# Second mixer of a two-block kernel: the output branch's matmuls, some POOL splits and several VectorE and ScalarE steps in another order

## The chip, the cores and the metric

The kernel is one program on one core of one Trainium2 chip. The metric is the device time of one execution in microseconds, as the median of several runs. Engines are named as the profile names them: PE (TensorE matmul), PEld (its weight loads), DVE (VectorE), ACT (ScalarE), POOL (GpSimd), SP (SyncE).

## The reference

Two transformer blocks run one after the other on `x` (1 x 512 x 1024, float32). The change lies in the second block's mixer, and there in three pieces: the mLSTM heads, the output branch `b_r` and the gating of the GLA heads.

```python
a_qk, a_v, a_o, a_gates, b_q, b_k, b_v, b_r, b_lr = jnp.split(hn @ w_in, idx, axis=-1)
h_fw = mlstm_chunkwise(q_a, k_a, v_a, i_fw, log_sigmoid(f_fw))          # 4 heads, dk 64, dv 128
h_bw = flip(mlstm_chunkwise(flip(q_a), flip(k_a), flip(v_a), flip(i_bw), flip(log_sigmoid(f_bw))))
y_a = sigmoid(a_o) * head_rms_norm(h_fw + h_bw, mlstm_norm)
o_fw, o_bw = gla_chunkwise(...), flip(gla_chunkwise(...flipped...))     # 4 heads, dk 64, dv 128
y_b = silu(b_r) * head_rms_norm(o_fw + o_bw, gla_norm)
mix = concatenate([y_a, y_b], axis=-1) @ w_out
x = x + rms_norm(mix, norm_mix_post)
```

## The kernel before, in words

All activations stay in SBUF, transposed (features on partitions, 512 tokens on the free axis). Every weight matrix arrives in units of 128x1024 float32 (`UNITS`, a table of names and places) through a ring of six slots: SP loads a unit into `RAW`, POOL splits it (`split`, L435) into a rounded high part `WH` (L442, TENSOR_SCALAR) and a low part `WL` (L445, TENSOR_TENSOR), PE multiplies high by high, low by high and high by low (`mm3`, L533 to L535), and `s_used` frees the slot. Each engine runs a list written out by hand; semaphores are the only ties between lists, and nothing is reordered at run time. So a wait on one engine holds everything that is written behind it there.

The part around the change, in order of time:

- **Level steps** (`level_steps(1, ...)`, 790 to 817 us): the second pair of GLA heads. Between its steps PE computes the output branch's units `br` 0 and 1 in halves (L533 to L535, `GH`,`GL`), into PSUM banks 4 and 5.
- **Recurrence** (817 to 866 us): a loop over n = 0..16, four heads h of four 128-token blocks j each, n = 4h + j. PE computes the scores of step n (`lstm_scores`, two 512-column matmuls, L1130 and L1131), perhaps a third of an output-gate unit (`output_gate`, units `br` 2 and 3 into bank 7), perhaps the broadcast of the next head's stabilisers (`stabilisers`, L1057), then the weighted product of step n-1 (`lstm_mix`, ten 129-column matmuls, L1148; called mix n-1 below) and, from n = 11 on, a transpose of one GLA head (`turn_output`, L1182). ACT computes the exponential weights of step n (L1766 off the diagonal, L1771 on it, from `MASKED`). DVE multiplies scores by weights (`weighted`, L2429), which releases the mix. After each head ACT copies the eight sums from PSUM to `NUM` (L1784), DVE forms reciprocal denominators (`state_out`: L2450, L2453, L2455), ACT scales one direction (`scaled_states`, L1741) and DVE adds the other (`state_sum`, L2461, four instructions).
- **GLA gating**, in the same loop: DVE squares and sums `YB` (`head_squares`, L2393 and L2394) into `BSS`, ACT takes the root (L1794, L1795; between two table loads), DVE the reciprocal (L2518), POOL multiplies `YB` (L514, four instructions), PE transposes, DVE gates (`yb_gated`, L2483). The output branch is read from PSUM by DVE (`gate_read`, L2357) and becomes silu on ACT (heads 0 and 1, L1753) or x(1+tanh(x/2)) by ACT and DVE (heads 2 and 3: L1791, and `gate_product`, L2477).
- **Output projection** (`wo2`, from 866 us): four units at a time, k block by k block; the last four k blocks need the mLSTM heads, which DVE finishes under the first ones.

POOL's list in the recurrence, beside weight splits: `masked(h)` (L479) adds the causal mask to head h's stabilisers, which ACT's L1771 waits for; then the high and low parts of the keys and queries of heads 2 and 3 (L495 to L507); the four `YB` multiplies; and the low parts of the gated heads (L518).

Of the kernel before, what the change touches and what calls it, by code (L numbers as in the profile page):

```python
# [104 lines left out]
def build(nc, dram, out):  # L105

    ctx = ExitStack()
    with ctx:
# [259 lines left out]
        TBANK = (7, 0, 1, 7, 4, 5, 6, 7)  # L368
# [65 lines left out]
        def _(pool):  # L434
# [48 lines left out]

            masked(0)
# [3 lines left out]
            pool.wait_ge(s_split, UNITS["wo2"][0] + 4)  # L488
            for e, (own, far) in enumerate(((UPPER, LOWER), (LOWER, UPPER))):
                done = 6 * e  # L490
                if e:
                    pool.wait_ge(s_pk, done)
                    masked(1)
                    pool.wait_ge(s_masked, 2)
                nc.gpsimd.tensor_scalar(KS[1][own, e, :], AK[own, 1, :], 1.0, 1.0, ALU.mult, ALU.mult).then_inc(s_pk, 1)  # L495
                pool.wait_ge(s_pk, done + 1)
                nc.gpsimd.tensor_tensor(KS[1][far, e, :], AK[own, 1, :], KS[1][own, e, :].bitcast(F32), ALU.subtract
                                        ).then_inc(s_pk, 1)
                pool.wait_ge(s_pk, done + 2)
                nc.gpsimd.tensor_scalar(QD[1][e][own], AQ[own, 1, :], 1.0, 1.0, ALU.mult, ALU.mult).then_inc(s_pk, 1)  # L500
                pool.wait_ge(s_pk, done + 3)
                nc.gpsimd.tensor_scalar(QD[1][e][far], AQ[own, 1, :], 1.0, 1.0, ALU.mult, ALU.mult).then_inc(s_pk, 1)
                pool.wait_ge(s_pk, done + 4)
                nc.gpsimd.tensor_tensor(QZ[1][e][own], AQ[own, 1, :], QD[1][e][own].bitcast(F32), ALU.subtract
                                        ).then_inc(s_pk, 1)
                pool.wait_ge(s_pk, done + 5)
                nc.gpsimd.memset(QZ[1][e][far].bitcast(F32), 0.0).then_inc(s_pk, 1)  # L507
# [2256 lines left out]
```

## Time and profile before

| | before |
|---|---|
| median of 3 runs | 1283.74 us (1283.4 to 1284.9) |
| the profiled execution, its own time | 1284.93 us |
| its span | 1283.0 us |
| PE busy | 1262.9 us (98%) |
| POOL, DVE, ACT busy | 768.1, 694.4, 410.2 us |
| mean granted clock of PE | 0.998 |

PE is busy nearly throughout, so a row counts only where it makes PE wait or run slower. "Idle before, and its releaser" in a row is the time for which that engine stood still ahead of the instruction, and the instruction of another engine that let it go on.

### The profile page before, as it was taken

The page shows a single profiled execution, that of the slowest core. Times are in us where ns is not written, and L with a number is a line of the kernel's source. Part 1 is how long each engine was busy: PE and PEld are TensorE (multiplying, and loading weights), DVE is VectorE, ACT ScalarE, POOL GpSimd, SP SyncE. Part 2 cuts the span into 40 slices and gives each one's busy share as a digit, 9 for nine tenths or more (in the row PEclk, how much of TensorE's full clock was granted, in tenths as well). Part 3 has the DMA queues.
Part 4 walks back from the last instruction along what each step waited for, and adds up shares of the span by engine and source line. Part 5 has one row for each costly group of instructions (what it writes and reads, how often), then busy time and mean ns, then how long its engine had stood idle before and what let it go on. Part 6 is the DMA issues. An engine that isn't in the chain of part 4 may idle for free.

```text
span 1283.0 us, 16588 instructions
## 1 busy us (share of the span) xinstructions
PE 1262.9 (98%) x6648; PEld 1042.3 (81%) x6648; DVE 694.4 (54%) x922; ACT 410.2 (32%) x740; POOL 768.1 (60%) x457
## 2 busy tenths in 40 slices
PE   8999999999999999999999999989999999999998
PEld 6888877888888888888888788778988888888886
DVE  5443564867544442122466879685777764447003
ACT  4333474322211111002346356583532221110002
POOL 6854533576666656768665545553369676666660
PEclk9999999999999999999999999999999999999999
DMA  7222211333233323323333222102132333222331
GB/s 289 82 66 83 82 51 50 99 99 99 99 99 99 91 69 116 97 95 125 101 99 98 67 67 81 51 17 71 62 132 99 99 99 99 97 92 95 96 98 66
DMA packets 34241, 117.88 MB, mean 92 GB/s; under 512 B 3812, under 2 KB 4388, under 8 KB 34036
## 3 DMA queue, kind: packets, MB, share of 16 engines
q1 hardware_dynamic: 32832, 114.51, 27.8%
q10 hardware_dynamic: 1332, 2.31, 0.5%
q8 instruction: 53, 0.87, 0.3%
q14 instruction: 24, 0.20, 0.0%
HBM read 114.71 MB, written 2.10 MB: 91 GB/s over the span
## 4 chain that ended last, share of the span: by engine, by line
PE 91%; DVE 4%; ACT 2%; POOL 1%; issue 1%; DMA 0%; DVEq 0%; SPq 0%; POOLq 0%; ACTq 0%
PE PS L533 28%; PE PS L535 28%; PE PS L534 28%; PE PS L753 1%; PE PS L1033 1%; PE PS L730 1%; DVE AL L1904 1%; PE PS L741 1%; PE PS L565 1%; PE PS L566 1%; PE PS L570 1%; DVE ACC L1914 1%; PE PS L620 1%; DVE TMP L2351 1%; DMA X<-in_x 0%
## 5 line engine op out<-in xcount | busy, mean ns | idle before, releaser
L445 POOL TENSOR_TENSOR WL<-RAW,WH 128x1024 fp32r<-128x1024 f32 (+1 forms) x207 | 488.6, 2360 | 17.3
L442 POOL TENSOR_SCALAR WH<-RAW 128x1024 fp32r<-128x1024 f32 (+1 forms) x207 | 224.0, 1082 | 402.0 <-DMA RAW<-in_w 359.9
L533 PE MATMUL PS<-AH,WH 128*128 128x512 f32 x896 | 351.6, 392 | 2.6 <-DVE AL L1904 2.6
L535 PE MATMUL PS<-AH,WL 128*128 128x512 f32 x896 | 348.8, 389 | 0.0
L534 PE MATMUL PS<-AL,WH 128*128 128x512 f32 x896 | 348.7, 389 | 0.0
L533 PEld LDWEIGHTS PS<-AH,WH 128*128 128x128 f32 x896 | 168.2, 188 | 41.3 <-issue 3.2
L535 PEld LDWEIGHTS PS<-AH,WL 128*128 128x128 f32 x896 | 168.2, 188 | 35.2
L534 PEld LDWEIGHTS PS<-AL,WH 128*128 128x128 f32 x896 | 168.3, 188 | 34.6 <-issue 0.5
L1478 ACT ACTIVATE TMP<-PAD,PRM 128x512 f32<-128x512 f32 x44 | 36.0, 819 | 120.0 <-DVE PAD L2159 120.0
L533 PE MATMUL PS<-SH,WH 128*128 128x512 f32 x176 | 68.5, 389 | 0.0
L534 PE MATMUL PS<-SL,WH 128*128 128x512 f32 x176 | 68.5, 389 | 0.0
L535 PE MATMUL PS<-SH,WL 128*128 128x512 f32 x176 | 68.5, 389 | 0.0
L533 PE MATMUL PS<-WH,SH 128*128 128x512 f32 x176 | 68.5, 389 | 0.0
L534 PE MATMUL PS<-WL,SH 128*128 128x512 f32 x176 | 68.5, 389 | 0.0
L535 PE MATMUL PS<-WH,SL 128*128 128x512 f32 x176 | 68.5, 389 | 0.0
L1483 ACT ACTIVATE SH<-TMP 128x512 fp32r<-128x512 f32 x44 | 27.9, 634 | 122.1 <-DVE TMP L2174 122.1
L2165 DVE SCALAR_TENSOR_TENSOR TMP<-PAD,PRM,TMP 128x512 f32<-128x512 f32 x44 | 46.9, 1066 | 36.7 <-ACT TMP L1478 36.7
L2174 DVE TENSOR_TENSOR TMP<-TMP 128x512 f32<-128x512 f32 x44 | 59.6, 1354 | 7.0 <-ACT TMP L1481 2.8
L2154 DVE TENSOR_TENSOR TMP<-PS,RS 128x512 f32<-128x512 f32 x44 | 30.2, 687 | 57.0 <-PE PS L535 57.0
L1481 ACT ACTIVATE TMP<-TMP 128x512 f32<-128x512 f32 x44 | 27.9, 635 | 97.3 <-DVE TMP L2168 97.3
L2177 DVE TENSOR_TENSOR SL<-TMP,SH 128x512 fp32r<-128x512 f32 x44 | 40.4, 917 | 30.8 <-ACT SH L1483 30.8
L533 PE MATMUL PS<-YH,WH 128*128 128x512 f32 (+1 forms) x144 | 55.0, 382 | 0.9 <-issue 0.5
(381 smaller groups left out, 2108.0 us busy)
## 6 DMA issues: line engine op xcount, KB each, us to landing
RAW<-in_w SPq DMA_DIRECT2D x185, 512.0 KB, 3.6
RAW<-in_w SPq DMA_DIRECT2D x16, 384.0 KB, 3.0
RAW<-in_w SPq DMA_DIRECT2D x16, 320.0 KB, 2.8
X<-in_x SPq DMA_DIRECT2D x4, 512.0 KB, 6.7
BT<-in_bias SPq DMA_DIRECT2D x1, 2048.0 KB, 8.2
out<-FX SPq DMA_DIRECT2D x4, 256.0 KB, 2.1
out<-FX ACTq DMA_DIRECT2D x4, 256.0 KB, 2.1
PIN<-in_p ACTq DMA_DIRECT2D x1, 512.0 KB, 3.3
```

Source lines behind the costliest of these rows:

```text
L442: nc.gpsimd.tensor_scalar(WH[:, slot, 0:width], RAW[:, slot, 0:width], 1.0, 1.0, ALU.mult, ALU.mult).then_inc(s_hi, 1)
L445: nc.gpsimd.tensor_tensor(WL[:, slot, 0:width], RAW[:, slot, 0:width], WH[:, slot, 0:width].bitcast(F32), ALU.subtract).then_inc(s_split, 1)
L533: nc.tensor.matmul(o, lh, rh, start=start, stop=False)
L534: nc.tensor.matmul(o, lh, rl, start=False, stop=False)
L535: return nc.tensor.matmul(o, ll, rh, start=False, stop=stop)
L1478: A(TMP[:, j, :], PAD[:, j, 0:T], ACT.Identity, bias=prm_at("fcb" + sfx, 0, i, 2, j), scale=prm_at("fcw" + sfx, 0, i, 2, j)).then_inc(S["t ...
L1481: A(TMP[:, j, :], TMP[:, j, :], func).then_inc(S["act"].sem, 1)
L1483: A(at(SH, i, j, 2), TMP[:, 2 + j, :], ACT.Copy).then_inc(S["sh"].sem, 1)
L2154: V_.tensor_tensor(TMP[:, 2 + j, :], pb[2 * ((2 * i + j) % FB) + 1], RS[:], ALU.mult).then_inc(S["up"].sem, 1)
L2165: V_.scalar_tensor_tensor(t, PAD[:, j, 1:T + 1], prm_at("fcw" + sfx, FC, i, 2, j), t, ALU.mult, ALU.add).then_inc(S["ta"].sem, 1)
L2174: V_.tensor_tensor(TMP[:, 2 + j, :], TMP[:, j, :], TMP[:, 2 + j, :], ALU.mult).then_inc(S["h"].sem, 1)
L2177: V_.tensor_tensor(at(SL, i, j, 2), TMP[:, 2 + j, :], at(SH, i, j, 2).bitcast(F32), ALU.subtract).then_inc(S["sl"].sem, 1)
```

## The change

The same instructions run on PE, POOL and ACT, in another order; DVE's list also keeps all its work. Part by part:

1. **PE.** `output_gate` computes `br` 2 and 3 in quarters (6 matmuls) at n = 1, 2, 4, 5 and 7, 8, 9, 10; before, in thirds (9, 9 and 6) at n = 0, 1, 2 and 7, 8, 9. In the level steps the units `br` 0 and 1 are now issued as two quarters where a half was issued, by a new `quarter_unit`; the list of matmuls there is the same as before. Two transposes use other banks (`TBANK`), with their waits.
2. **POOL.** `masked(0)` no longer waits behind the split of `wo2` unit 2, which follows it; `masked(1)` comes after the first keys instead of after the first keys and queries; the split of `wo2` unit 3 moves from behind `masked(0)` to between the `YB` multiplies and `masked(3)`.
3. **ACT.** Head 1's output gate takes the tanh route, at n = 2; the tanh of heads 2 and 3 moves from n = 5, 11 to n = 7, 12. The weights of steps 13 and 15 are computed one step earlier, at n = 12 and 14, the former ahead of the copy to `NUM`. The two roots cover 4 and 12 columns instead of 8 and 8.
4. **DVE.** The squares of GLA heads 0 and 1 leave the level steps and stand between the two `gate_read`s; `gate_read` of 2 and 3 moves from n = 3, 10 to n = 6, 11 (behind `weighted`); `gate_product` to n = 4, 9, 13; `state_sum(0)` from n = 7 to 8, its squares to n = 9, its opening gate to n = 10; `state_sum(2)` from n = 15 to behind the loop, after the last `weighted`.

```diff
-            split_range(UNITS["ffn"][0] + 3, UNITS["wo2"][0] + 3)
+            split_range(UNITS["ffn"][0] + 3, UNITS["wo2"][0] + 2)
...
+            pool.wait_ge(s_split, UNITS["wo2"][0] + 2)
             masked(0)
-            split_range(UNITS["wo2"][0] + 3, UNITS["wo2"][0] + 4)
+            split(UNITS["wo2"][0] + 2)
...
+            key_parts(0, UPPER, LOWER)
+            masked(1)
+            pool.wait_ge(s_masked, 2)
+            query_parts(0, UPPER, LOWER)
+            key_parts(1, LOWER, UPPER)
+            query_parts(1, LOWER, UPPER)
             masked(2)
             pool.wait_ge(s_bsr, 1)
             for h in range(H2):
                 y = YB[:, h, :].rearrange("p (i c) -> p i c", i=NT)
                 r = BSS[:, NT * h:NT * h + NT].rearrange("p (i o) -> p i o", o=1).to_broadcast([P, NT, DV])
                 nc.gpsimd.tensor_tensor(y, y, r, ALU.mult).then_inc(s_ybr, 1)
+            split(UNITS["wo2"][0] + 3)
             masked(3)
...
+            def quarter_unit(u, o, quarter):
+                if quarter == 0:
+                    ready(u)
+                ks = range(2 * quarter, 2 * quarter + 2)
+                ins = col_tiles(u, ks, ks, o, GH, GL, start=(quarter == 0), stop=(quarter == 3))
+                if quarter == 3:
+                    ins.then_inc(s_used, 1)
...
+            GATES = {1: ((2, 0),), 2: ((2, 1),), 4: ((2, 2),), 5: ((2, 3),),
+                     7: ((3, 0),), 8: ((3, 1),), 9: ((3, 2),), 10: ((3, 3),)}
...
-                if n < 3:
-                    output_gate(n)
-                if 7 <= n < 10:
-                    output_gate(n - 4)
+                for m, quarter in GATES.get(n, ()):
+                    output_gate(m, quarter)
...
+                if n < NT * H2 and n not in (13, 15):
+                    weights(n)
+                if n in (12, 14):
+                    weights(n + 1)
...
-                if n in (5, 11):
-                    m = 2 if n == 5 else 3
+                if n in (2, 7, 12):
+                    m = (n + 3) // 5
                     act.wait_ge(s_brr, m + 1)
-                    A(TANH[m - 2][:], BR[:, m, :], ACT.Tanh, scale=0.5).then_inc(s_br, 1)
+                    A(TANH[m % 2][:], BR[:, m, :], ACT.Tanh, scale=0.5).then_inc(s_br, 1)
...
-                if n in (3, 10):
-                    gate_read(2 if n == 3 else 3)
                 if n:
                     weighted(n - 1)
+                    if n in (6, 11):
+                        gate_read(n // 5 + 1)
                     if n % NT == 1 and n > NT:
                         state_out(n // NT - 1)
-                    if n in (7, 11, 15):
-                        if n < 2 * NT:
-                            dve.wait_ge(s_ms2, 2 * NT)
-                        state_sum(n // NT - 1)
-                        if n < 2 * NT:
-                            state_squares(0)
-                            state_opened(0)
+                    if n in (8, 11):
+                        state_sum(n // 8 + n // 11 - 1)
+                    if n == 9:
+                        state_squares(0)
+                    if n == 10:
+                        state_opened(0)
...
-                if n in (6, 12):
-                    gate_product(2 if n == 6 else 3)
+                if n in (4, 9, 13):
+                    gate_product((n + 2) // 5)
...
+            state_sum(H2 - 2)
             state_out(H2 - 1)
```

How the lists stand at three places. **DVE at n = 8 to 10**, before (the reciprocal of the GLA sums, `weighted(8)`, `state_out(1)`, the read of gate 3, `weighted(9)`):

```order
L2518 RECIPROCAL COL<-COL 128x16 [waits s_gn]
L2429 SCALAR_TENSOR_TENSOR WT<-PS,WT 128x512 [waits s_w,s_ms2]
L2429 SCALAR_TENSOR_TENSOR WT<-PS,WT 128x128 [waits s_w]
L2450 SCALAR_TENSOR_TENSOR COL<-NUM 128x8 [waits s_num]
L2453 TENSOR_TENSOR COL<-COL 128x4 [waits s_vc]
L2453 TENSOR_TENSOR COL<-COL 128x4
L2455 RECIPROCAL COL<-COL 128x8 [waits s_vc]
L2357 TENSOR_TENSOR BR<-PS,RS 128x512 [waits s_used]
L2429 SCALAR_TENSOR_TENSOR WT<-PS,WT 128x384 [waits s_w,s_ms2]
L2429 SCALAR_TENSOR_TENSOR WT<-PS,WT 128x256 [waits s_w]
```

and now:

```order
L2443 SCALAR_TENSOR_TENSOR WT<-PS,WT 128x512 [waits s_w,s_ms2]
L2443 SCALAR_TENSOR_TENSOR WT<-PS,WT 128x128 [waits s_w]
L2464 SCALAR_TENSOR_TENSOR COL<-NUM 128x8 [waits s_num]
L2467 TENSOR_TENSOR COL<-COL 128x4 [waits s_vc]
L2467 TENSOR_TENSOR COL<-COL 128x4
L2469 RECIPROCAL COL<-COL 128x8 [waits s_vc]
L2407 TENSOR_TENSOR TMP<-YM 128x512
L2408 TENSOR_REDUCE COL<-TMP 128x4 [waits s_vc]
L2491 SCALAR_TENSOR_TENSOR BR<-TANH_107,BR 128x512 [waits s_br]
L2443 SCALAR_TENSOR_TENSOR WT<-PS,WT 128x384 [waits s_w,s_ms2,s_vc]
L2443 SCALAR_TENSOR_TENSOR WT<-PS,WT 128x256 [waits s_w]
```

The squares of mLSTM head 0 (L2407, L2408) and the gate product of head 2 (L2491) stand ahead of `weighted(9)`, where the read of gate 3 stood.

**POOL from `masked(2)` to the low parts of the gated heads**, before:

```order
L479 TENSOR_TENSOR MASKED_119<-TMP,NEG 128x1024 [waits s_bcc,s_pk]
L514 TENSOR_TENSOR YB<-YB,COL 128x512 [waits s_bsr]
L514 TENSOR_TENSOR YB<-YB,COL 128x512 x3
L479 TENSOR_TENSOR MASKED_120<-STB,NEG 128x1024 [waits s_bcc]
L518 TENSOR_TENSOR YL<-BR,YH 128x512 [waits s_y2h] x4
```

and now:

```order
L478 TENSOR_TENSOR MASKED_119<-TMP,NEG 128x1024 [waits s_bcc,s_pk]
L518 TENSOR_TENSOR YB<-YB,COL 128x512 [waits s_bsr]
L518 TENSOR_TENSOR YB<-YB,COL 128x512 x3
L442 TENSOR_SCALAR WH<-RAW 128x1024 [waits s_raw2,s_used]
L445 TENSOR_TENSOR WL<-RAW,WH 128x1024 [waits s_hi]
L478 TENSOR_TENSOR MASKED_120<-STB,NEG 128x1024 [waits s_bcc]
L523 TENSOR_TENSOR YL<-BR,YH 128x512 [waits s_y2h] x4
```

One split (two instructions) now stands between the multiplies and `masked(3)`.

**DVE at the end of the loop**, before (`state_sum(2)`, the gating of head 3, `weighted(15)`, `state_out(3)`):

```order
L2461 SCALAR_TENSOR_TENSOR YM<-NUM,COL,TMP 128x128 [waits s_hst]
L2461 SCALAR_TENSOR_TENSOR YM<-NUM,COL,TMP 128x128 x3
L2483 SCALAR_TENSOR_TENSOR BR<-PS,PRM,BR 128x512 [waits s_br,s_y2t,s_hf]
L2429 SCALAR_TENSOR_TENSOR WT<-PS,WT 128x128 [waits s_w,s_ms2]
L2429 SCALAR_TENSOR_TENSOR WT<-PS,WT 128x512 [waits s_w]
L2441 SCALAR_TENSOR_TENSOR COL<-PS,COL 128x3 [waits s_mo]
```

and now:

```order
L2497 SCALAR_TENSOR_TENSOR BR<-PS,PRM,BR 128x512 [waits s_br,s_y2t]
L2443 SCALAR_TENSOR_TENSOR WT<-PS,WT 128x128 [waits s_w,s_ms2]
L2443 SCALAR_TENSOR_TENSOR WT<-PS,WT 128x512 [waits s_w]
L2475 SCALAR_TENSOR_TENSOR YM<-NUM,COL,TMP 128x128 [waits s_hst]
L2475 SCALAR_TENSOR_TENSOR YM<-NUM,COL,TMP 128x128 x3
L2455 SCALAR_TENSOR_TENSOR COL<-PS,COL 128x3 [waits s_mo,s_hf]
```

The four additions of `state_sum(2)` have gone from ahead of the last two `weighted` instructions to behind them.

## Rows read from the trace of the kernel before

**Rows 1.** The page: busy time by engine, and the chain that ended last, by engine
```profile
PE 1262.9 (98%) x6648; PEld 1042.3 (81%) x6648; DVE 694.4 (54%) x922; ACT 410.2 (32%) x740; POOL 768.1 (60%) x457
PE 91%; DVE 4%; ACT 2%; POOL 1%; issue 1%; DMA 0%; DVEq 0%; SPq 0%; POOLq 0%; ACTq 0%
```

**Rows 2.** Waits of PE, 800 to 900 us: total, times, longest
```profile
PE PS L1148 <- DVE WT L2429: 4.6, 5, 2.2
PE PS L533 <- ACT YB L1610: 0.8, 1, 0.8
```

**Rows 3.** Timeline of PE in the recurrence: start, length, instruction, [idle before it]
```profile
833.22 1.38 PE L1148 MATMUL PS<-VA,WT 128*128 128x129 f32 x10 [1.15 <-DVE WT L2429]
...
843.51 1.76 PE L1148 MATMUL PS<-VA,WT 128*128 128x129 f32 x10 [0.47 <-DVE WT L2429]
...
849.74 1.38 PE L1148 MATMUL PS<-VA,WT 128*128 128x129 f32 x10 [0.42 <-DVE WT L2429]
...
853.74 1.76 PE L1148 MATMUL PS<-VA,WT 128*128 128x129 f32 x10
...
864.15 2.29 PE L1148 MATMUL PS<-VA,WT 128*128 128x129 f32 x10 [2.18 <-DVE WT L2429]
866.10 0.78 PE L533 MATMUL PS<-YH,WH 128*128 128x512 f32 x1
...
868.73 0.39 PE L533 MATMUL PS<-YH,WH 128*128 128x512 f32 x1
868.97 0.39 PE L534 MATMUL PS<-YL,WH 128*128 128x512 f32 x1
```

**Rows 4.** Stretches of 2 us: length, PE busy (instructions), granted clock, DMA share, GB/s
```profile
864.00:866.00 2.00, 1.74 (x9) 0.80 0.00 0
866.00:868.00 2.00, 2.00 (x8) 0.50 0.01 4
```

**Rows 5.** Timeline of DVE in the recurrence
```profile
835.64 1.67 DVE L2477 SCALAR_TENSOR_TENSOR BR<-TANH,BR 128x512 f32<-128x512 f32 x1
...
846.49 0.87 DVE L2450 SCALAR_TENSOR_TENSOR COL<-NUM 128x8 f32<-128x8 f32 x1 [1.46 <-ACT NUM L1784]
847.39 1.04 DVE L2453 TENSOR_TENSOR COL<-COL 128x4 f32<-128x4 f32 x2
...
849.14 1.68 DVE L2429 SCALAR_TENSOR_TENSOR WT<-PS,WT 128x384 f32<-128x384 f32 x4
...
854.20 0.68 DVE L2477 SCALAR_TENSOR_TENSOR BR<-TANH,BR 128x512 f32<-128x512 f32 x1
...
860.97 2.15 DVE L2461 SCALAR_TENSOR_TENSOR YM<-NUM,COL,TMP 128x128 f32<-128x128 f32 x4 [0.51 <-ACT TMP L1741]
...
876.90 0.75 DVE L2489 SCALAR_TENSOR_TENSOR YL<-PS,PRM,YH 128x512 fp32r<-128x512 f32 x1 [0.69 <-ACT YH L1722]
```

**Rows 6.** Timeline of POOL in the recurrence
```profile
819.87 1.06 POOL L442 TENSOR_SCALAR WH<-RAW 128x1024 fp32r<-128x1024 f32 x1
821.01 2.40 POOL L445 TENSOR_TENSOR WL<-RAW,WH 128x1024 fp32r<-128x1024 f32 x1
...
835.49 1.27 POOL L504 TENSOR_TENSOR QZ<-AQ,QD 64x512 fp32r<-64x512 f32 x1
...
844.29 4.04 POOL L514 TENSOR_TENSOR YB<-YB,COL 128x512 f32<-128x512 f32 x4 [4.02 <-DVE COL L2518]
850.05 2.38 POOL L479 TENSOR_TENSOR MASKED<-STB,NEG 128x1024 f32<-128x1024 f32 x1 [1.72 <-ACT STB L1732]
```

**Rows 7.** The same two engines in the last feed-forward, 1005 to 1008 us
```profile
1005.51 2.77 DVE L2168 SCALAR_TENSOR_TENSOR TMP<-PAD,PRM,TMP 128x512 f32<-128x512 f32 x1
...
1005.02 2.71 POOL L445 TENSOR_TENSOR WL<-RAW,WH 128x1024 fp32r<-128x1024 f32 x1
```

**Rows 8.** Timeline of ACT: the wait for `masked(1)`, and head 1's copy to `NUM`
```profile
831.97 0.70 ACT L1771 ACTIVATE WT<-MASKED,COL 128x128 f32<-128x128 f32 x2 [3.24 <-POOL MASKED L479]
...
845.30 1.16 ACT L1784 ACTIVATE NUM<-PS 128x387 f32<-128x387 f32 x3 [0.97 <-PE PS L1148]
```

More of the change, by code:

```diff
@@ L482, in masked, with key_parts @@
                                         ).then_inc(s_masked, 1)
+            def key_parts(e, own, far):
+                nc.gpsimd.tensor_scalar(KS[1][own, e, :], AK[own, 1, :], 1.0, 1.0, ALU.mult, ALU.mult).then_inc(s_pk, 1)
+                pool.wait_ge(s_pk, 6 * e + 1)
+                nc.gpsimd.tensor_tensor(KS[1][far, e, :], AK[own, 1, :], KS[1][own, e, :].bitcast(F32), ALU.subtract
+                                        ).then_inc(s_pk, 1)
+                pool.wait_ge(s_pk, 6 * e + 2)
@@ L484, in _ @@
+            pool.wait_ge(s_split, UNITS["wo2"][0] + 2)
             masked(0)
-            split_range(UNITS["wo2"][0] + 3, UNITS["wo2"][0] + 4)
+            split(UNITS["wo2"][0] + 2)
             pool.wait_ge(s_aqk, 4)
             pool.wait_ge(s_gs, 2 * NT)
[L488 to L507, printed above, removed]
@@ L1750, in _ @@
             heads_out(1)
[L1751 to L1753 removed]
+            act.wait_ge(s_brr, 1)
+            A(BR[:, 0, :], BR[:, 0, :], ACT.Silu).then_inc(s_br, 1)
             A(COL[:, 247:248], EPS_C, ACT.Exp)
[L1755 to L1774 removed]
@@ new lines, in weights @@
+            def weights(n):
+                h, j = divmod(n, NT)
+                if j == 0:
+                    act.wait_ge(s_bcc, 2 * h + 2)
+                if n >= 3:
+                    act.wait_ge(s_mo, n - 2)
+                for d in range(2):
+                    c = CG[:, j, d, h + H2 * d:h + H2 * d + 1]
+                    off = slice((j + 1) * P, T) if d == 0 else slice(0, j * P)
+                    if off.stop > off.start:
+                        A(WT[:, n % 3, d, off], STAB[h % 2][:, d, off], ACT.Exp, bias=c)
+                if j == 0:
+                    act.wait_ge(s_masked, h + 1)
+                for d in range(2):
+                    c = CG[:, j, d, h + H2 * d:h + H2 * d + 1]
+                    A(WT[:, n % 3, d, tokens(j)], MASKED[h % 2][:, d, tokens(j)], ACT.Exp, bias=c
+                      ).then_inc(s_w, 1)
+                if j == 2 and h < H2 - 1:
+                    stabilisers_copied(h + 1)
@@ L2406, in _ @@
                     score_low()
-                if n >= NT + 2:
-                    link(head_squares(YB, n - NT - 2, BSS, ACC[:]))
             dve.wait_ge(s_gb, 2 * NT)
-            for m in range(2):
-                gate_read(m)
+            gate_read(0)
+            for h in range(2):
+                link(head_squares(YB, h, BSS, ACC[:]))
+            gate_read(1)
             def gated(h):
```

76 lines of the change are left out of this document (29 added, 47 removed).

## The prediction

> **What bounds the kernel now.** The page comes first: PE is busy 98% of the span and 91% of the chain that ended last [rows 1]. The change adds and removes no matmul, so it can only take away time in which PE stands still or runs slowly, or add such time. PE's waits between 800 and 900 us are therefore read next: 4.6 us in five waits for DVE's `weighted` before a mix (L1148), and 0.8 us for the copy of `YB` [rows 2]. PE's timeline shows where: before mix 4 (1.15), mix 7 (0.47), mix 9 (0.42) and mix 15 (2.18) [rows 3]. After the last one PE is also slow. Mix 15 takes 1.95 us to the next matmul (864.15 to 866.10) where 1.05 is usual, and the first six matmuls of `wo2` take 2.63 us (866.10 to 868.73), while the matmuls after them follow each other at 0.23 to 0.24 us [rows 3]. The granted clock says why: 0.80 between 864 and 866 and 0.50 from there to 868 [rows 4], and the matmuls at 868.73 are back to full speed [rows 3], so PE ran at 1.2 in place of 2.4 GHz from about 865.2 to 868.6. The clock fell some 3 us after the wait of 2.18 us had begun. In all, some 8 us of waits and slow matmuls lie in the recurrence. A gain above 0.2% (2.6 us), about the least that a measurement of this kernel can tell from no change, needs a third of them.
>
> **What takes DVE's time.** `weighted` is late each time, so DVE's rows decide. A DVE instruction that reads two SBUF tensors stands until the POOL instruction under way has ended. L2477 began at 835.64 and took 1.67 us, POOL's L504 ended at 836.76, and L2477 ended 0.55 later [rows 5, 6]; without POOL beside it the same instruction takes 0.68 [rows 5]. The tiny L2450 (8 columns) took 0.87, to the end of the third `YB` multiply, and the pair L2453 took 1.04, to the end of the fourth [rows 5, 6]. In the feed-forward, L2168 took 2.77 and ended 0.55 after a POOL low part [rows 7]. `weighted` reads one operand from PSUM and isn't held: at 849.14 four instructions took 1.68 in spite of nothing to spare [rows 5]. The Trainium skill (SBUF — State Buffer, section "SBUF: two separate sides") states this as a rule: the port pair shared by VectorE and GpSimd is an exclusive lock for a whole instruction, and the loser is fully blocked. It speaks against this change, and the trace agrees: all four waits just read end with the POOL instruction.
>
> **The change, part by part.** Times are those of the profiled execution; E is the moment when mix 11's last matmul ends, 855.5 before (853.74 + 1.76 [rows 3]).
>
> *Level steps and head of the loop: nothing of their own.* The matmuls of `br` 0 and 1 stay as they are. Mix 0 now has 6 gate matmuls ahead of it, not 18, and waits for its weights: they come 0.57 earlier (one silu less), at 822.2, and PE is ready at 820.5. PE's idle time grows by some 1.7 there, but the 12 matmuls are worth more further on. `masked(1)` ends 3.7 us earlier (at 828.2 for 831.9), because the first head's three query steps and their low part no longer precede it, so ACT's 3.24 [rows 8] and PE's 1.15 go. Counting 0.55 for a pair of scores, 1.03 for a mix, 1.38 for six gate matmuls and 0.45 for stabilisers, PE reaches mix 7 at 841.7, 1.8 earlier than at 843.51, with six gate matmuls still to come at n = 9 and six at n = 10. It would be ready for mix 9 at 847.7.
>
> *Mixes 9 to 11: +2.6.* ACT's tanh, two table loads and roots end at 841.3; DVE's `state_sum(0)` has ended by then, so POOL's `YB` multiplies start at 841.6 instead of 844.29 and last 4.04 [rows 6], to 845.65. The split of `wo2` unit 3 comes right behind them: 1.06 for the high part and 2.40 for the low part (as in the split at 819.87 [rows 6]), to 849.2; then `masked(3)`, 2.38 [rows 6], to 851.7. POOL reads SBUF without a break from 841.6 to 851.7. In this stretch DVE has four steps with two SBUF inputs ahead of `weighted(9)`: L2450, the pair L2453, the squares of head 0 and the gate product of head 2. `NUM` is complete at 844.9 (ACT copies it in 1.16 [rows 8] behind the weights of step 8, whose table load sets them). Each step gets its turn at a boundary between POOL instructions: 845.65, 846.8, 849.2 and 851.7. With the gate product's 0.55 behind the last, `weighted(9)` starts at 852.7 and mix 9 at 853.3. If the first three catch one boundary earlier each, `weighted(9)` starts at 850.4 and mix 9 at 850.9. Before, mix 9 was at 849.74 [rows 3]. To mix 11 DVE then has the opening gate 0.68, `weighted` 0.9, the read of gate 3 0.65, four additions 1.1 and `weighted`: mix 11 starts 3.8 later, at 857.1, in the first case. In the second the opening gate waits for `masked(3)` too, and it starts at 856.25. E becomes 858.5 or 857.6, against 855.5: +3.0 or +2.1. I take the middle, +2.6.
>
> *From E to mix 15: -1.65.* Before, 8.65 (855.5 to 864.15). `state_sum(2)` (2.15, and 0.51 of waiting before it [rows 5]) leaves DVE's path, the gate product of head 3 (0.68) enters it. Now the path is: copy to `NUM` 1.2, `state_out` 0.6, gate product 0.65, three readings of the turned heads at 0.72, two `weighted` at 0.85, and 0.35 to the first half of the last, with 0.3 of gaps: 7.0. The weights of steps 13 and 15, computed a step early, keep ACT off this path; POOL is idle there until its first low part.
>
> *The clock after mix 15: -2.15.* PE's last idle times are under 1 us, so the clock stays up: 0.9 of mix 15 and 1.26 of the six matmuls (2.63 less 6 at 0.228) come back.
>
> *A new long idle time before mix 9: +0.85.* PE is ready at 847.7 and waits 3.2 to 5.6 us, longer than the 2.18 after which the clock fell. At least nothing (the clock stays), at most half of the 3.4 us that it was down [rows 4], 1.7. No row decides; I take the middle.
>
> *`state_sum(2)` behind `weighted(15)`: +0.4.* It meets POOL's low parts of the gated heads, as the four additions at 860.97 did (2.15 for 1.1 [rows 5]), and delays the mLSTM gating by up to 1.7 us. The block of `wo2` that first needs a gated mLSTM head had 1.5 us to spare (its low part ended at 877.65 [rows 5], the block began at 879.1), and loses 1.3 of these as PE no longer runs slowly. Bounds 0 and 0.85, middle 0.4. If that cover were gone as a whole, it would cost 1.7.
>
> *POOL's split of unit 3* must be done by mix 15 + 1.1, and is by 849.2. SP's loads of the next units wait for `br` 2 and 3, which end 8 us and 3 us later than before; the unit in `br` 2's slot is split only at 879.
>
> Sum: 2.6 - 1.65 - 2.15 + 0.85 + 0.4 = +0.05, on a profiled execution of 1284.93 us. The median of the runs is 1283.74, 1.2 below it; the forecast is **1283.8 us, no change that can be measured**. Its own range: -0.8 for the early boundaries with no clock loss and no late wait, less another 1.65 for the two middles (-1.7 in all), to +1.7 with all three at their upper ends: 1282.0 to 1285.5.
>
> **The rivals.**
>
> *A, faster.* DVE isn't held in the stretch, since its steps happen to fall between POOL's or tiny and tensor-scalar forms take no lock. For it: the PSUM forms pass freely. Against it: three kinds of step are seen held [rows 5], one of them 8 columns wide. Then `weighted(9)` starts at 849.0 and mix 9 at 849.6, mix 11 ends at 854.8 (-0.7), and the idle time is too short for the clock: -0.7 - 1.65 - 2.15 = -4.5, so 1279.2.
>
> *B, slower.* The clock falls in the idle time before mix 9 and doesn't return while the recurrence lasts, since mixes of 129 columns and short waits follow, not the dense matmuls under which it rose at 868.6 [rows 4]. Price: 0.8 more for each of 7 mixes, 0.4 for each of 5 pairs of scores, 0.3 for each of 4 transposes, 8.8, of which DVE's waits hide 1.9: +6.9 in place of +0.85, so 1289.9. For it: at 865.2 it fell under just such a mix. Against it: between 817 and 862 nothing but such work kept it at 1.00. It decides if the granted clock is still 0.5 at 858 us.
>
> *C, nothing is different.* The lists differ on all four engines, so this is excluded, except in the level steps, where it holds.
>
> *D, the late wait grows.* If the mLSTM gating also loses to POOL's low part of head 3, the first three blocks no longer hide it: +1.3 more than the forecast, 1285.1. It lies inside the range.
>
> **How the numbers follow.** The forecast has 0.56 with D; A has 0.27 (its half-way forms, with one or two of the four steps free, lie between 1279 and 1282); B has 0.08 whole, and 0.04 for a clock that is down for longer than 3.4 us but rises before `wo2`. 0.05 is left for a forecast at its lower end with a gain at the head that I count at nothing. That gives faster by over 0.2% 0.31, within 0.2% 0.57, slower 0.12. The range goes from A's 1279.2 to the forecast's upper end with part of B, 1286.8, and leaves out B whole and half of A's scatter.
>
> **What would show it.** Right: POOL without a gap from about 841.6 to 851.7; the squares of head 0 and the gate product on DVE far longer than 0.7, each ending 0.55 after a POOL instruction; PE idle for 3 us or more before mix 9; mix 15 1 us later than before or thereabouts, in 1.05 us; and the first `wo2` matmuls at 0.23. Wrong: `weighted(9)` before 849.5, or an idle time before mix 9 under 1.5 us; then the term of +2.6 falls. A granted clock of 0.5 beyond 858 is B.

## The result, and the profile after

The changed kernel takes 1287.81 us (median of 7 runs, 1287.05 to 1288.7), the kernel before 1283.93 us in the same session (7 runs): ratio 1.0027, 95% interval 1.0017 to 1.0037. By the ratio it is slower by 3.5 us; the two medians differ by 3.9. The forecast was no change, 1283.8 us, and the time lies above the range (1279.2 to 1286.8) too. The profiled execution has a span of 1286.0 us (before 1283.0), with a mean granted clock of 0.997.

The page's busy times and its chain by engine, against [rows 1]:

```profile
PE 1264.3 (98%) x6648; PEld 1044.7 (81%) x6648; DVE 702.6 (55%) x923; ACT 408.9 (32%) x740; POOL 769.0 (60%) x457
PE 91%; DVE 6%; ACT 2%; issue 1%; DMA 0%; POOL 0%; DVEq 0%; SPq 0%; ACTq 0%
```

PE's work is the same and takes 1.4 us more, which is slow clock, as its matmul count hasn't changed. DVE is busy for 8.2 us more, with one instruction more (0.7 us, the gate product that head 1's tanh route needs). Only 2.2 us of this lie between 820 and 900 us (54.7 for 52.4), and 3.9 lie before 770 us, where the lists are the same; so the total isn't the reading to go by, and the rows of the held instructions below are. PE's waits from 812 to 900 us, against [rows 2]:

```profile
PE PS L1164 <- DVE WT L2443: 7.3, 3, 4.7
PE PS L538 <- DVE YL L2503: 0.8, 1, 0.8
PE PS L538 <- ACT YB L1619: 0.2, 1, 0.2
```

Five waits for `weighted` became three, but they are 2.7 us longer together. PE's timeline, against [rows 3]: mix 0 and the scores after it, mixes 9, 10, 11 and 13, mixes 14 and 15 in one row, the first block of `wo2`, and the late wait.

```profile
822.68 1.45 PE L1164 MATMUL PS<-VA,WT 128*128 128x129 f32 x10 [1.79 <-DVE WT L2443]
823.79 0.77 PE L1146 MATMUL PS<-QD,KS 128*128 128x512 f32 x1
...
854.30 2.33 PE L1164 MATMUL PS<-VA,WT 128*128 128x129 f32 x10 [4.65 <-DVE WT L2443]
857.28 1.60 PE L1164 MATMUL PS<-VA,WT 128*128 128x129 f32 x10
859.62 1.28 PE L1164 MATMUL PS<-VA,WT 128*128 128x129 f32 x10
...
864.67 1.38 PE L1164 MATMUL PS<-VA,WT 128*128 128x129 f32 x10 [0.85 <-DVE WT L2443]
866.80 2.49 PE L1164 MATMUL PS<-VA,WT 128*128 128x129 f32 x20
869.05 0.48 PE L538 MATMUL PS<-YH,WH 128*128 128x512 f32 x1
...
882.00 0.50 PE L538 MATMUL PS<-YH,WH 128*128 128x512 f32 x1 [0.85 <-DVE YL L2503]
```

Mix 9 comes 4.6 us later than before, mix 11 5.9, and the last mixes run without a wait ahead of them: E, the end of mix 11, is 860.9, and from there to mix 15 (867.85, the second half of the row at 866.80) it takes 6.95 us. The stretches of PE (length, busy, granted clock, DMA share, GB/s), against [rows 4]:

```profile
820.00:823.00 3.00, 1.21 (x7) 1.00 0.00 0
823.00:826.00 3.00, 3.00 (x15) 0.63 0.01 3
826.00:829.00 3.00, 3.00 (x18) 0.80 0.00 0
850.00:853.00 3.00, 0.00 (x0) 1.00 0.59 175
853.00:856.00 3.00, 1.70 (x9) 0.75 0.02 5
856.00:859.00 3.00, 3.00 (x18) 0.68 0.01 3
859.00:862.00 3.00, 3.00 (x25) 1.00 0.00 0
...
866.00:868.00 2.00, 2.00 (x18) 1.00 0.00 0
```

The clock fell twice in this execution, after the idle time before mix 0 and after the one before mix 9, and no longer after mix 15. DVE and POOL around the long wait, against [rows 5, 6]; DVE first (squares of head 0, gate product of head 2, `weighted(9)`, and `state_sum(2)` at the end):

```profile
848.12 2.78 DVE L2407 TENSOR_TENSOR TMP<-YM 128x512 f32<-128x512 f32 x1
...
851.53 2.12 DVE L2491 SCALAR_TENSOR_TENSOR BR<-TANH,BR 128x512 f32<-128x512 f32 x1
853.68 0.89 DVE L2443 SCALAR_TENSOR_TENSOR WT<-PS,WT 128x384 f32<-128x384 f32 x2
...
867.99 3.52 DVE L2475 SCALAR_TENSOR_TENSOR YM<-NUM,COL,TMP 128x128 f32<-128x128 f32 x4
```

```profile
842.83 4.04 POOL L518 TENSOR_TENSOR YB<-YB,COL 128x512 f32<-128x512 f32 x4 [2.30 <-DVE COL L2531]
846.83 1.04 POOL L442 TENSOR_SCALAR WH<-RAW 128x1024 fp32r<-128x1024 f32 x1
847.96 2.39 POOL L445 TENSOR_TENSOR WL<-RAW,WH 128x1024 fp32r<-128x1024 f32 x1
850.30 2.79 POOL L478 TENSOR_TENSOR MASKED<-STB,NEG 128x1024 f32<-128x1024 f32 x1
```

The split's low part ends at 850.35 and the squares at 850.90; `masked(3)` ends at 853.09 and the gate product at 853.65. Both end 0.55 after a POOL instruction, and each takes 3 to 4 times the 0.68 that it needs [rows 5]. Only then does `weighted(9)` start.

### The profile page after: what moved, and what is told of

It is laid out like the page before. It is cut to its first block, busy times and chain, and to the rows that moved or that the text cites. A ratio compares the mean times of both kernels' runs of the same rounds, so it can differ in the third digit from the quotient of the medians.

```text
span 1286.0 us, 16591 instructions
## 1 busy us (share of the span) xinstructions
PE 1264.3 (98%) x6648; PEld 1044.7 (81%) x6648; DVE 702.6 (55%) x923; ACT 408.9 (32%) x740; POOL 769.0 (60%) x457
## 3 DMA queue, kind: packets, MB, share of 16 engines
q10 hardware_dynamic: 1332, 2.31, 0.5%
## 4 chain that ended last, share of the span: by engine, by line
PE 91%; DVE 6%; ACT 2%; issue 1%; DMA 0%; POOL 0%; DVEq 0%; SPq 0%; ACTq 0%
PE PS L538 28%; PE PS L540 27%; PE PS L539 27%; PE PS L1164 1%; PE PS L758 1%; PE PS L1038 1%; PE PS L735 1%; DVE AL L1918 1%; PE PS L746 1%; PE PS L570 1%; PE PS L571 1%; PE PS L575 1%; DVE ACC L1928 1%; PE PS L625 1%; DVE TMP L2365 1%
```

## The experiments

The theory for the loss: POOL reads SBUF without a break for 10 us, DVE's steps with two SBUF inputs stand behind it, and PE's idle time that follows also costs clock. The rivals: DVE's own new list, or PE's new spread of the gate work, is at fault; and, later, that clock rows of one execution say nothing of the median. All ratios are to the kernel before, run on the same chip in the same session; 0.0010 is 1.3 us, and the change stands at 1.0027. An interval reaches some 1.2 us to either side, so where two experiments differ by less than that, the medians are given as well: the executions of the kernel before fall into two parts (experiment 11), and a ratio depends on how many of each part its session has.

**1. Both of POOL's splits back at their old places** (the changed kernel; unit 2 ahead of `masked(0)`, unit 3 behind it; `masked(1)` stays early).

```diff
-            split_range(UNITS["ffn"][0] + 3, UNITS["wo2"][0] + 2)
+            split_range(UNITS["ffn"][0] + 3, UNITS["wo2"][0] + 3)
...
             masked(0)
-            split(UNITS["wo2"][0] + 2)
+            split(UNITS["wo2"][0] + 3)
...
-            split(UNITS["wo2"][0] + 3)
             masked(3)
```

> The changed kernel with its two POOL splits put back: wo2 unit 2 ahead of masked(0), unit 3 right behind masked(0), none between the YB multiplies and masked(3); masked(1) stays early. Theory L (in the changed kernel DVE's two-input steps ahead of weighted(9) are held by the unbroken POOL stretch from 842.8 to 853.1): the squares of head 0 take 0.7 instead of 2.78 and the gate product 0.6 to 0.7 instead of 2.12, mix 9 starts at 850 instead of 854.3, PE's wait before it is 0.5 to 1 instead of 4.65, the clock stays up there, mix 11 starts 3.5 to 4.5 earlier, and the time falls by 3.5 to 4.5 us, to about 1283.6. Theory H (the gate matmuls that are missing ahead of mix 0, and the clock that falls there, are the cause): the clock still falls at 822.7, and the time falls by less than 1 us. Theory S (state_sum(2) behind the loop is the cause): no change beyond 0.5 us.

Measured: 1283.25 us, ratio 0.9995 (0.9986 to 1.0003). DVE's timeline (squares, gate product, opening gate):

```profile
846.28 0.64 DVE L2406 TENSOR_TENSOR TMP<-YM 128x512 f32<-128x512 f32 x1
...
847.56 0.68 DVE L2490 SCALAR_TENSOR_TENSOR BR<-TANH,BR 128x512 f32<-128x512 f32 x1
...
849.08 2.31 DVE L2486 SCALAR_TENSOR_TENSOR YM<-AO,YM 128x512 f32<-128x512 f32 x1
```

The instructions are the same, and 2.78 and 2.12 us became 0.64 and 0.68. The opening gate takes the hold over: it ends at 851.39, 0.54 after `masked(3)` (848.48 + 2.37). The two splits together are worth 4.1 us (4.6 by the medians), more than the whole loss. They weren't put back one by one; the split of unit 3 is the one that leaves the held stretch, and experiment 11 moves it alone.

**2. DVE's order back** (squares of head 0 and the gate product of head 2 behind `weighted(9)`).

```diff
-                    if n == 9:
-                        state_squares(0)
                     if n == 10:
+                        state_squares(0)
                         state_opened(0)
...
-                if n in (4, 9, 13):
+                if n in (4, 10, 13):
```

> The changed kernel with two DVE steps moved: the squares of mLSTM head 0 and the gate product of head 2 stand behind weighted(9), not ahead of it; POOL's list as changed. Theory L: weighted(9) starts at 848.2, behind the reciprocal, mix 9 at 849.4, where PE is ready; but the squares, the opening gate and the gate product then meet the same POOL instructions, so weighted(10) starts at 853 to 854, and PE's wait of 4.65 before mix 9 becomes one of 2 to 4 before mix 10. Mix 11 starts at 856.5 to 857.5 instead of 859.6, and the time falls by 1 to 3 us, to 1285 to 1287. If the order on DVE alone is the cause (the steps are simply long), mix 11 starts 3.5 us or more earlier and the time is 1284 or less. H and S: under 0.5 us.

Measured: 1286.83 us, ratio 1.0016 (1.0007 to 1.0026). Mix 9 comes at 848.96 without a wait, and mix 10 waits 3.56 us instead: the squares take 2.02 us from 848.36, the opening gate 2.13 from 851.02. The hold moves one mix on, and the clock falls there, for longer than in the change:

```profile
854.26 2.52 PE L1164 MATMUL PS<-VA,WT 128*128 128x129 f32 x10 [3.56 <-DVE WT L2443]
```

```profile
853.00:856.00 3.00, 1.74 (x8) 0.54 0.00 0
856.00:859.00 3.00, 3.00 (x14) 0.50 0.01 3
859.00:862.00 3.00, 3.00 (x22) 0.82 0.00 0
```

The time is 1.0 us under the change by the medians, in the range of theory L and far from the 1284 or less that DVE's order alone would have given. So that order alone isn't the cause.

**3. PE's head** (`br` 2 in quarters at n = 0, 1, 1, 2).

```diff
-            GATES = {1: ((2, 0),), 2: ((2, 1),), 4: ((2, 2),), 5: ((2, 3),),
+            GATES = {0: ((2, 0),), 1: ((2, 1), (2, 2)), 2: ((2, 3),),
```

> The changed kernel with the quarters of output-gate unit br 2 at n = 0, 1, 1, 2 instead of 1, 2, 4, 5, so that 18 matmuls instead of 6 stand ahead of mix 0. Theory H: PE's 1.79 us before mix 0 goes and the clock stays up there; everything up to mix 7 comes 1.2 to 1.7 us earlier, and the time falls by 2 us or more. Theory L: the clock stays up at the head too, but n = 4 and 5 have no gate matmuls, so PE waits for its weights before mixes 4 and 5 as the kernel before did; ACT's roots and POOL's multiplies start about 1.2 us earlier, the held stretch stays as long, mix 9 starts about 1 us earlier than 854.3, and the time falls by 0.5 to 1.5 us.

Measured: 1284.85 us, ratio 1.0004 (0.9996 to 1.0013). No wait is left before mix 0, the clock stays at 1.00 there, and mix 9 comes at 851.02 after a wait of 3.83. The squares are held for 1.30 and the gate product for 2.12: reached earlier, the first falls between other POOL instructions. The head, which the prediction counted at nothing, is worth 2.9 us here. That is theory H's figure (2 us or more) and above theory L's (0.5 to 1.5): the gate matmuls at the head are a cause too. Part of the gain comes through POOL: `weighted(9)` starts at 850.41 and mix 9 at 851.02, which is the prediction's case of steps that catch one boundary earlier (850.4 and 850.9).

```profile
851.02 1.68 PE L1164 MATMUL PS<-VA,WT 128*128 128x129 f32 x10 [3.83 <-DVE WT L2443]
```

**4. `state_sum(2)` back at n = 15** (the changed kernel; the call behind the loop goes).

```diff
-                    if n in (8, 11):
-                        state_sum(n // 8 + n // 11 - 1)
+                    if n in (8, 11, 15):
+                        state_sum(n // 8 + n // 11 + n // 15 - 1)
```

> The changed kernel with state_sum(2) put back ahead of the gating of head 3 and weighted(15), as before. Theory S: its 3.52 us behind the loop and PE's wait of 0.85 before the block of wo2 that needs the first mLSTM head go, and the time falls by 1 us or more. Theory L: PE waits about 2 us before mix 15 again, the clock falls behind it and costs some 2 us, so mix 15 starts 1.7 us later and wo2 loses 1.3; less the 0.85 the time rises by 2 to 3.5 us, to about 1290.5.

Measured: 1289.58 us, ratio 1.0044 (1.0031 to 1.0058). Mix 15 waits 1.79 us again, the clock falls after it, and the late wait for `YL` (0.85) is gone. The move is the good part of the change, worth some 2 us in it (2.2 by the ratios, 1.8 by the medians, from 5 executions).

```profile
868.67 2.10 PE L1164 MATMUL PS<-VA,WT 128*128 128x129 f32 x10 [1.79 <-DVE WT L2443]
```

```profile
870.00:872.00 2.00, 2.00 (x8) 0.50 0.00 0
```

**5. The same move alone, in the kernel before.**

```diff
-                    if n in (7, 11, 15):
+                    if n in (7, 11):
...
+            state_sum(H2 - 2)
             state_out(H2 - 1)
```

> The kernel before with one step of the change: state_sum(2) moved behind weighted(15), all else as before. If the tail terms of the prediction hold by themselves: mix 15 starts about 1.7 us earlier than before and without the wait of 2.18, in 1.05 us instead of 1.95, wo2 starts at the full clock, and the block of wo2 that needs the first mLSTM head waits 0.4 to 0.9. The time falls by 2.5 to 3.5 us against before (1.65 + 2.15 less the late wait), to about 1281.4. If moving it only shifts the wait to that block (a rival: the time goes to the mLSTM heads instead), the change is under 1 us.

Measured: 1282.25 us, ratio 0.9983 (0.9974 to 0.9992): 2.2 us. The wait before mix 15 is 0.72 for 2.18 [rows 3], now for ACT's weights. The clock stays at 1.00, and the late wait that was expected doesn't come, as `state_sum(2)` takes only 2.16 here. The gain lies between the two expectations, and is less than the 3.8 that the prediction's two terms for this end of the loop make; against the lower part of the executions of the kernel before it is 1.3. Experiment 13 says why.

**6. Experiments 1 and 3 together.**

> The changed kernel with both the POOL splits and the head's gate matmuls put back (the two earlier experiments together). If both act on different stretches their gains add up, 4.6 + 3.0: about 1280.2. If the head acts mostly through when POOL's unbroken stretch falls, then with that stretch gone it gives 1 us or less: 1282.3 to 1283.3.

Measured: 1282.36 us, ratio 0.9986 (0.9977 to 0.9995). Both are needed to get below the kernel before by more than the noise; their gains (4.1 and 2.9) add to 5.3 only. Behind experiment 1 the head gives 1.2 us more (0.9 by the medians), and 1282.36 is in the range of the second expectation: most of what the head is worth acts through POOL's unbroken stretch.

**7. Experiment 1, `br` 2 at n = 0, 1, 2, 4, and the opening gate behind `masked(3)`** (`state_opened(0)` at n = 12 for 10).

> The changed kernel with the POOL splits put back, the quarters of br 2 at n = 0, 1, 2, 4, and the opening gate of mLSTM head 0 moved from n = 10 to n = 12, behind masked(3). Theory L: PE's wait of 1.05 before mix 10 in the run with the splits put back is the opening gate's 2.31 beside masked(3); it goes. With the head's wait gone as well the time is 1.5 to 3 us under that run: 1280.3 to 1281.8. If the opening gate isn't what held mix 10, the time is that of the run with splits and head put back.

Measured: 1280.88 us (7 runs, 1280.08 to 1281.45), ratio 0.9973 (0.9962 to 0.9983). It beats both kernels. PE's waits:

```profile
PE PS L1163 <- DVE WT L2442: 2.5, 4, 0.8
PE PS L537 <- DVE YL L2502: 0.9, 1, 0.9
PE PS L537 <- ACT YB L1618: 0.7, 1, 0.7
```

The opening gate now comes at 852.67, when POOL has nothing to do, and takes 0.68 us. Nothing before mix 9, 10 or 11 is over 0.7.

**8. The clock before mix 9 by itself**: the changed kernel with 16 matmuls of 512 columns in that idle time, whose results nobody reads.

```diff
+                if n == 10:
+                    pe.wait_ge(s_bcc, 2 * H2)
+                    for _ in range(16):
+                        nc.tensor.matmul(pb[0], GH[:, 0, tokens(0)], GH[:, 1, :], start=True, stop=True)
                 if n:
                     lstm_mix(n - 1)
```

> The changed kernel with 16 matmuls of 512 columns added on PE ahead of mix 9, into bank 0, which nothing reads before it is written anew; they lie in PE's idle time of 4.65 us and last 3.7. They take no wait away. If the fall of the clock before mix 9 costs what the prediction's upper bound says (1.7), the granted clock stays at 1.00 from 853 to 859, mixes 9 and 10 take 1.0 to 1.1 each, and the time falls by 1.2 to 1.7 us, to about 1286.3. If DVE alone sets the pace from mix 9 to mix 11, nothing changes.

Measured: 1286.13 us, ratio 1.0016 (1.0007 to 1.0025). PE's timeline, the filling and mix 9:

```profile
848.86 3.92 PE L1207 MATMUL PS<-GH 128*128 128x512 f32 x16
...
853.76 1.38 PE L1164 MATMUL PS<-VA,WT 128*128 128x129 f32 x10 [0.98 <-DVE WT L2447]
```

The clock stays at 1.00. Mix 9 lasts 1.38 us in place of 2.33. The fall costs 1.4 us by the ratios (1.0027 less 1.0016), 1.7 by the medians; the slowest of the 11 executions (1287.06) is where the fastest of the change is (1287.05).

**9. The same at the head**: seven such matmuls ahead of mix 0.

> The changed kernel with seven 512-column matmuls ahead of mix 0, after its waits for the bank and before its wait for the weights; they write a bank that mix 0 starts anew, and nobody reads them. It prices the clock at the head alone. Theory (the 1.8 us of idle time before mix 0 let the clock fall, and what PE then does slowly costs some 1.5 us in most executions, which the prediction counted at nothing): granted clock 1.00 from 820 to 829, mix 0 where it was (822.7) or 0.3 later, mix 1 at 825.9 for 827.3, and 1.0 to 1.6 us less in all, 1286.3 where the changed kernel has 1287.8. Rival (the fall at the head is an accident of the one profiled execution, since the traces of four variants with the same idle time keep 1.00 there): within 0.5 us of the changed kernel, 1287.3 to 1288.3.

Measured: 1287.24 us, ratio 1.0021 (1.0012 to 1.0030). The clock stays at 1.00 through 829 and mix 1 comes at 825.39. The gain is 0.8 us by the ratios and 0.6 by the medians, not clear of the noise: short of the theory's 1.0 to 1.6 us, and just outside the rival's 0.5. So the fall at the head doesn't seem to be in most executions; of the five traces with this wait (the change, experiments 1, 2, 4 and 8) it is in one. Its trace also lets the prediction's clockwork be checked with the head's loss taken out: `YB` begins at 841.64 and mix 9 at 853.11, where 841.6 and 853.3 were forecast.

**10. Both fillings.**

> The changed kernel with both fills, seven matmuls ahead of mix 0 and sixteen ahead of mix 9. The sixteen alone gave 1286.1. Theory (the two clock losses add): 1284.8 to 1285.2, no granted clock under 1.00 from 817 to 866, and then still 1 us or so above the kernel before, which is the wait for POOL itself. Rival (the head's clock costs nothing on the average): 1285.8 to 1286.4, as with the sixteen alone.

Measured: 1285.82 us, ratio 1.0009 (1.0000 to 1.0018). No stretch from 817 to 868 is under 1.00. The theory's 1284.8 to 1285.2 is missed, and the median is at the lower edge of the rival's range, by which the head's clock costs nothing: it is 0.3 us under experiment 8 (0.9 by the ratios). The two losses together are 2.0 us by the medians and 2.3 by the ratios. What is left for the waits themselves, net of what the change gains, is 1.2 us by the ratio; against the lower part of the executions of the kernel before that were timed beside it (1283.4) it is 2.4.

**11. The reverse: POOL's late split in the kernel before**, all other lists as before.

```diff
             masked(0)
-            split_range(UNITS["wo2"][0] + 3, UNITS["wo2"][0] + 4)
...
+            split(UNITS["wo2"][0] + 3)
+            pool.wait_ge(s_split, UNITS["wo2"][0] + 4)
             masked(3)
```

> The kernel before with one POOL step moved: the split of unit 3 of wo2 behind the YB multiplies and ahead of masked(3), as in the change, all other lists as before. The reverse of the second experiment. The split's 3.5 us leave the head: masked(1) ends by 829 and the 1.15 us before mix 4 go. Theory (the lock holds DVE's steps with two SBUF inputs): YB at 843 to 847, split to 850.6, masked(3) to 853; the squares of head 0 and the opening gate take over 1.5 us each or end with a POOL instruction, mix 10 or 11 waits 2 us or more, and the time is 0 to 1.5 us above the kernel before. Rival (DVE isn't held, the loss of the change came from its own lists on DVE and PE): mixes 9 to 11 follow each other as before, 1 us earlier, and the time is 1 us or more below the kernel before.

Measured: 1284.1 us, ratio 0.9999 (0.9990 to 1.0008). `state_sum(1)` stands behind the split and `masked(3)` (DVE's timeline), where it needs 1.12 without POOL beside it:

```profile
850.27 3.77 DVE L2461 SCALAR_TENSOR_TENSOR YM<-NUM,COL,TMP 128x128 f32<-128x128 f32 x4 [0.35 <-ACT TMP L1741]
```

and mix 11 waits 1.70. What the head gained (mix 4, which waited 1.15, doesn't wait) is given back, so the hold is there whatever the other lists are. The theory had named the wrong steps: the squares of head 0 and the opening gate were done before the stretch began (0.69 and 0.68), `state_sum(1)` was held instead, and mix 11 waits 1.70 where 2 or more was expected. It put the time at 0 to 1.5 us above before; the ratio is at the edge of that, and the median is 0.7 above the lower part of the executions of the kernel before that were timed beside it (1283.4). The trace shows something more: mix 15, its wait, and the stretches after it (PE).

```profile
864.81 1.76 PE L1148 MATMUL PS<-VA,WT 128*128 128x129 f32 x10 [2.17 <-DVE WT L2429]
866.32 0.47 PE L533 MATMUL PS<-YH,WH 128*128 128x512 f32 x1
```

```profile
864.00:866.00 2.00, 1.08 (x7) 1.00 0.00 0
866.00:868.00 2.00, 2.00 (x13) 1.00 0.01 4
```

The same wait as in the kernel before, 2.17 for 2.18, and here the clock doesn't fall [rows 3, 4]. The 11 times of this experiment aren't in two parts (1283.84 to 1284.59), which no run here explains. The 112 executions of the kernel before that were timed with experiments 1 to 13 fall into two parts: 58 at 1284.3 us or less (median 1283.5, mean granted clock 0.999 or 1.000 in 55), 54 at 1284.5 or more (median 1285.2, clock 0.998 in all). The execution from which the prediction was made, 1284.93 us at 0.998, is one of the upper part. Both parts appear in every session.

**12. Filling the wait before mix 15 in the kernel before, first try.**

```diff
+                if n == NT * H2:
+                    pe.wait_ge(s_yg, H2)
+                    for _ in range(7):
+                        nc.tensor.matmul(pb[0], GH[:, 0, tokens(0)], GH[:, 1, :], start=True, stop=True)
```

> The kernel before with seven 512-column matmuls (1.6 us) in its idle time of 2.2 us ahead of mix 15, into a bank that wo2 starts anew; nobody reads them. The 82 timed executions of the kernel before so far fall into two groups: 43 at 1284.3 us or less (median near 1283.6, mean granted clock mostly 0.999), 39 at 1284.6 or more (median near 1285.2, clock 0.998). The profiled execution that the prediction was made from, 1284.93 us, is one of the upper group; another trace with the same 2.17 us wait kept its clock at 1.00. Theory (the groups differ by the clock after mix 15, which falls in about half of the executions, so the forecast's gain of 2.15 us exists only in half of them): all executions in the lower group, none above 1284.6, median 1283.3 to 1283.8, ratio 0.9988 to 0.9995 of a median of before that lies between the groups. Rival (the groups come from elsewhere and the clock after mix 15 falls in all executions): both groups appear, each 2 us lower, median near 1282.3, ratio near 0.9983. Second rival (the fall has nothing to do with the idle time): as before, both groups, ratio 1.0000.

Measured: 1285.69 us, ratio 1.0010 (1.0001 to 1.0019), five executions from 1284.5 to 1284.7 and six from 1285.7 to 1286.9. It doesn't test what it was made for. The filling waits for the last gated head, which DVE reads behind `state_sum(2)`:

```profile
864.31 2.24 PE L1198 MATMUL PS<-GH 128*128 128x512 f32 x7 [1.97 <-DVE BR L2487]
866.34 2.35 PE L1148 MATMUL PS<-VA,WT 128*128 128x129 f32 x10
```

It comes after the idle time and adds to it. Two parts are still there, each about 1 us later.

**13. The same, started with three of the four heads** (`H2 - 1`, and eight matmuls), so inside the idle time.

> The kernel before with eight 512-column matmuls in the idle time ahead of mix 15, started where three of the four gated heads are there (859.6), so right behind mix 14's turned head: from about 862.0 to 863.9, not behind the idle time as in the experiment before this one. Theory (the two groups of executions of the kernel before differ by the clock after mix 15): mix 15 at 864.2, granted clock 1.00 through 872, wo2 at 865.3 or so; one group only, 1283.0 to 1284.3, no execution above 1284.6, median 1283.3 to 1283.8, ratio 0.9985 to 0.9999 of a median of before that falls in either group. Rival 1 (the clock falls there in all executions, the groups are something else): both groups, 2 us lower, lower ones at 1281.5. Rival 2 (the fall doesn't hang on the idle time): both groups as before, in about the same shares.

Measured: 1283.65 us, ratio 0.9993 (0.9984 to 1.0002), all 11 executions between 1283.14 and 1284.07. The filling, mix 15, and a stretch after it:

```profile
861.68 2.10 PE L1198 MATMUL PS<-GH 128*128 128x512 f32 x8
864.12 1.75 PE L1148 MATMUL PS<-VA,WT 128*128 128x129 f32 x10 [0.35 <-DVE WT L2433]
```

```profile
866.00:868.00 2.00, 2.00 (x10) 1.00 0.01 4
```

The upper part is gone and the lower one is where it was; in the same session 10 of 15 executions of the kernel before were in the upper part. So the clock after mix 15 is what splits the executions of the kernel before, and in about half of them there is nothing to win from it.

## Why the prediction was wrong

**From mix 9 to the end of the loop the mechanism was right.** POOL reads from 842.8 to 853.1 with no gap over 0.1 us, the squares and the gate product end 0.55 behind POOL instructions, mix 9 starts at 854.3 (forecast 853.3), E to mix 15 takes 6.95 us (7.0), mix 15 and `wo2` run at full clock, and `state_sum(2)` meets POOL's low parts. Experiments 1 and 11 show the hold from both sides: 2.78 and 2.12 us against 0.64 and 0.68 with the splits put back. The Trainium skill (SBUF — State Buffer, section "SBUF: two separate sides") states it as a rule: a VectorE instruction with two SBUF inputs and a GpSimd instruction that reads SBUF exclude each other for a whole instruction. The trace agrees with it. Rival A, that DVE isn't held, falls with these numbers; so does B, as the clock was back at 1.00 by 859.

**The step that failed is "the clock after mix 15: -2.15".** It was read from one execution, at 1284.93 us, that has this loss, and the sum was then set against a median of 1283.74 that hasn't: the text took the 1.2 us between the two for an offset and subtracted it on top. In the lower part of the executions (1283.5) the term is 0; where the clock does fall it costs 1.6 to 1.7 us, the distance to the upper part. The three times that were shown, 1283.4, 1283.74 and 1284.93, already had the profiled one apart from the others by 1.2 to 1.5 us, over half of the term.

**The term "level steps and head of the loop: nothing of their own" was mis-sized.** The 1.7 us of idle time before mix 0 was foreseen and not priced: the clock could fall there as it does before mix 15. It did in the profiled execution (0.63 and 0.80 from 823 to 829), and costs between 0.3 and 0.9 us on the average (experiments 9, and 10 less 8; neither clear of the noise). The change of the head as a whole is worth more, 2.9 us (experiment 3). In that execution the slow mixes also shift `YB` from 841.6 to 842.8, and mix 9 with it.

**Two middles were taken where the upper ends held.** The clock before mix 9 cost 1.4 us (forecast 0.85, bounds 0 and 1.7); the late wait is 0.85 (forecast 0.4, bounds 0 and 0.85), as `state_sum(2)` took 3.52 us. An idle time of 4.65 us was set beside one of 2.18 as if it might pass without a fall; all five traces with one over 3.5 show the fall. The range's lower end was also worked out wrongly on the way: the early boundaries are 0.5 under the middle, not 0.8, and the two middles 1.25, not 1.65; the -1.7 in all is right. The mixes' +2.6 was near: with the clock held (experiment 10) E is at 858.7, 3.2 after the 855.5 before, at the upper bound.

**The sum again**, against the lower part of the executions. Mixes +3.2, tail -1.65 and late wait +0.85 are +2.4, and experiment 10, in whose trace no clock falls, is 2.4 us above the lower part of the executions timed beside it. The two clock losses add 2.0 (1287.81 less 1285.82), 1.4 to 1.7 of it before mix 9. That is +4.4; measured, 1287.8 less 1283.5, is +4.3. The forecast had 2.6 - 1.65 - 2.15 + 0.85 + 0.4 = +0.05. The miss is thus 2.15 for the clock that half of the executions never lost, 0.3 to 0.9 for the head's clock, and some 1.6 for three terms below their upper ends. What the head's wait costs beside its clock isn't separated: experiment 3 gains 2.9 us, more than the clock, and experiment 6 only 1.2 once POOL's stretch is broken, so most of it seems to be that an earlier PE meets POOL at another boundary.

## What to carry to other kernels

A loss read from one profiled execution is worth its size only if the median execution has it: look first at where the profiled one's own time stands among the others, and if it stands apart by much of that size, count the gain by share. Here a POOL split moved into a stretch where DVE had two-input steps cost what DVE then stood, and the opening gate moved to where POOL was idle took 0.68 us for 2.31: with POOL's old order, the gate work begun one step earlier and the opening gate late, the same change is 3.5 us faster than before by the ratio (3.0 by the medians) instead of 3.5 slower. Before an idle time on PE is accepted as a trade, price its clock too.

## What the runs showed of the hardware

Whether the clock falls after a short idle time of PE changes from one execution to the next. After 2.18 us before mix 15 it fell and after 2.17 at the same place it didn't (experiment 11). With some 1.8 us before mix 0 it fell in the trace of the change, and not in those of experiments 1, 2, 4 and 8; with 1.79 before mix 15 it fell (experiment 4). After 3.56 to 4.67 us it fell in all five traces that have such a wait (the change, experiments 2, 3, 4, 9). Even there it may not be certain: one of the ten executions of experiment 2, without a trace, took 1284.99 us at a mean clock of 1.000, the other nine 1285.58 to 1287.97 at 0.995 to 0.998. So an idle time of about 2 us was, in the kernel before, a chance of losing 1.6 us, not a cost of it, and it showed as two groups of times.

Whether the fall comes within or behind the idle time isn't fixed. In the change the granted clock is 1.00 up to 854.5, and PE had begun again at 854.30; in the kernel before it fell about 1 us after PE began again (864.15). In experiments 2 and 4 it fell while PE stood still, at about 853.3 and 852.9, ahead of mix 10 at 854.26 and mix 9 at 853.33. The slow part lasts some 3.4 us (854.5 to 857.9 in the change), and in experiment 2 twice that, from 853.3 to 860.1. Ahead of the return at 857.9 PE had run mixes of 129 columns with scores between them; ahead of the one in the kernel before, at 868.6, the 512-column matmuls of `wo2`.

DVE's hold isn't a matter of size: L2464, 8 columns wide, took 0.92 us at 845.98, to the end of a `YB` multiply, and 0.17 at 862.12 with POOL idle.
